# Grouped modulation matmuls and a reordered vector and scalar schedule in the first mixer of a two-block transformer kernel

### What is the reference?

```python
def even_mixer(t, layer_idx, w_in, ..., w_out, cos, sin):
    proj = t @ w_in
    y_a = diff_attention(proj[..., :3 * DIFF_WIDTH], ...)   # softmax(q1 k1) - lam * softmax(q2 k2), times v
    y_b = conformer_conv(proj[..., 3 * DIFF_WIDTH:], dw_w, dw_b, ln_g, ln_b)   # GLU, 31 taps, layer norm, SiLU
    return jnp.concatenate([y_a, y_b], axis=-1) @ w_out
...
    for l in range(DEPTH):
        mod = silu_c @ w_mod[l] + b_mod[l]
        mod_c = silu_cc @ w_mod[l] + b_mod[l]
```

### What was edited?

On TensorE the modulation chunks are taken out from among the convolution's matmuls: each portion of the convolution (12, 12, 12, 26 matmuls) now runs in one piece and its modulation chunks follow in one piece (4, 6, 6, 8, and 4 after the attention's output is turned, where it was 6, 6, 6, 8 and 2). The values `v0` are taken out of PSUM by VectorE instead of ScalarE. VectorE no longer waits for the low parts of `in0` before its convolution steps, runs them as 10, 6, 14, 4 and 28 instead of 14, 26, 4 and 18, and computes the angles ahead of the attention weights. ScalarE computes the step size and lambda exponentials later, 16 taps instead of 6 ahead of the softmax exponentials, and the sines right behind these; its separate SiLU on a spare element is gone, and it splits one more chunk of `out0` ahead of the convolution's SiLU.

```diff
--- before.py
+++ after.py
@@ -226,7 +226,7 @@
     w_in2, w_mod = a["w_in_2"], a["w_mod_2"]
     plan.gemm("in0", a["l0_w_in"], [512] * 5, at=[1536, 2048, 0, 512, 1024],
               modulated={n: (0, w_mod[0]) for n in range(1, 5)})
-    for name, n in (("mod0_scores", 6), ("mod0_rows", 6), ("mod0_turned", 6), ("mod0_values", 8), ("mod0_outputs", 2)):
+    for name, n in (("mod0_scores", 4), ("mod0_rows", 6), ("mod0_turned", 6), ("mod0_values", 8), ("mod0_outputs", 4)):
         plan.modulation(name, 0, w_mod[0], n)
     plan.gemm("out0", a["l0_w_out"], [512] * 2, halves=2)
     plan.modulation("mod0_norm", 0, w_mod[0], 4)
@@ -928,9 +928,6 @@
             taps(8, 16)
             in0_until(3, 1)
             evac_u(1)
-            nc.scalar.activation(dt, V_("log_dt"), ACT.Exp).then_inc(disc_a, 1)
-            act.wait_ge(lam_p, 2)
-            nc.scalar.activation(lamp, lamp, ACT.Exp).then_inc(lam_e, 1)
 
             def evac_qk0(b):
                 act.wait_ge(qk_tr, b + 1)
@@ -941,13 +938,12 @@
             evac_qk0(0)
             evac_qk0(1)
             in0_until(4, 3)
-            act.wait_ge(chunk_used, last_of("in0", 4))
-            for t, b in enumerate(pair_of("in0", 4)):
-                ins = nc.scalar.activation(v0[:, t, :], b[:, :], ACT.Copy, scale=back[:, t:t + 1])
-                step(ins) if t == 0 else ins.then_inc(evac, 1)
             evac_qk0(2)
             evac_qk0(3)
-            taps(16, 22)
+            nc.scalar.activation(dt, V_("log_dt"), ACT.Exp).then_inc(disc_a, 1)
+            act.wait_ge(lam_p, 2)
+            nc.scalar.activation(lamp, lamp, ACT.Exp).then_inc(lam_e, 1)
+            taps(16, 32)
             for qb in range(2):
                 act.wait_ge(max_done, qb + 1)
                 s, per = ((s0, 4), (s1, 2))[qb]
@@ -957,18 +953,18 @@
                     c = (i % per) * n
                     nc.scalar.activation(s[:, 2 * (i % DHEADS) + i // DHEADS, :], b[:, c:c + n], ACT.Exp, bias=mx0[:, 8 * qb + i:8 * qb + i + 1],
                                          accum_out=sm0[:, 8 * qb + i:8 * qb + i + 1]).then_inc(exp_done, 1)
+            act.wait_ge(disc_v, 1)
+            nc.scalar.activation(mag, t8a, ACT.Exp).then_inc(disc_a, 1)
+            nc.scalar.activation(sin_n, angle, ACT.Sin).then_inc(disc_a, 1)
+            nc.scalar.activation(sin_half, angle, ACT.Sin, scale=0.5).then_inc(disc_a, 1)
             act.wait_ge(wt_tr, 1)
             nc.scalar.activation(w0T, bank[4][:, :].rearrange("p (a b) -> p a b", a=DHEADS), ACT.Copy).then_inc(wt_ev, 1)
-            taps(22, 44)
+            taps(32, 44)
             act.wait_ge(wt_tr, 2)
             for b in range(2):
                 nc.scalar.activation(w1T[:, 4 * b:4 * b + 4, :], bank[b][:, :].rearrange("p (a b) -> p a b", a=4),
                                      ACT.Copy).then_inc(wt_ev, 1)
             taps(44, PE_TAPS)
-            act.wait_ge(disc_v, 1)
-            nc.scalar.activation(mag, t8a, ACT.Exp).then_inc(disc_a, 1)
-            nc.scalar.activation(sin_n, angle, ACT.Sin).then_inc(disc_a, 1)
-            nc.scalar.activation(sin_half, angle, ACT.Sin, scale=0.5).then_inc(disc_a, 1)
             for qb in range(2):
                 act.wait_ge(o_sq, qb + 1)
                 nc.scalar.activation(osd[:, 4 * qb:4 * qb + 4], osq[:, 4 * qb:4 * qb + 4], ACT.Sqrt, scale=1.0 / (2 * DH),
@@ -985,9 +981,7 @@
             nc.scalar.activation(scratch[:, 0:SEQ], scratch[:, SEQ:], ACT.Sqrt, bias=eps5).then_inc(conv_std, 1)
             for i, w in enumerate(("b_re", "b_im")):
                 act.dma_start(braw[i], a[w].rearrange("p (j c) -> p j c", j=SSM_J)).then_inc(b_in, 16)
-            settle()
-            step(nc.scalar.activation(spare, eps6, ACT.Silu))
-            hi_until(plan.first["out0"] + RING - 1)
+            hi_until(plan.first["out0"] + RING)
             act.wait_ge(conv_xc, 2)
             for c in range(CONV_T):
                 nc.scalar.activation(bank[2 + c // 2][:, SEQ * (c % 2):SEQ * (c % 2) + SEQ], yc[:, c, :], ACT.Silu,
@@ -1568,6 +1562,7 @@
 
             take_rotated(2, 0, back_q)
             take_rotated(3, DW, back)
+            take("in0", 4, lambda t, p: v.tensor_scalar(v0[:, t, :], p, back[:, t:t + 1], None, ALU.mult))
 
             conv_at = [0]
 
@@ -1604,8 +1599,7 @@
                     ins.then_inc(w_done, 1) if h == DHEADS - 1 else step(ins)
 
             dve.wait_ge(u_ev, 1)
-            dve.wait_ge(lo_ready, plan.split(plan.end("in0")))
-            conv(14)
+            conv(10)
             for qb in range(2):
                 dve.wait_ge(sc_done, qb + 1)
                 n, banks = ((P, (4, 5)), (SEQ, (0, 1, 2, 3)))[qb]
@@ -1619,15 +1613,16 @@
                     ins.then_inc(max_done, 1) if i == len(banks) - 1 else step(ins)
                 if qb == 0:
                     settle()
+            angles()
             dve.wait_ge(lam_e, 1)
             step(v.tensor_tensor(lam, lamp[:, 1:2], lamp[:, 0:1], ALU.subtract))
             settle()
             step(v.tensor_scalar(lam, lam, -0.2, None, ALU.add))
             settle()
             weights(0)
+            conv(6)
             weights(1)
-            angles()
-            conv(26)
+            conv(14)
             for qb in range(2):
                 dve.wait_ge(pv_done, qb + 1)
                 o = o0[:, qb, :].rearrange("p (h e) -> p h e", h=DHEADS)
@@ -2346,12 +2341,9 @@
                                  skip_group_check=True)
                 ins.then_inc(sc_done, 1)
 
-            def conv(first, last, mods):
-
-                j0, pieces = plan.first[mods], plan.end(mods) - plan.first[mods]
+            def conv(first, last):
+
                 for n in range(first, last):
-                    for j in range((n - first) * pieces // (last - first), (n + 1 - first) * pieces // (last - first)):
-                        mod_chunk(j0 + j)
                     w, c = divmod(n, 2)
                     pe.wait_ge(tap_set, n + 1)
                     ins = mm(scratch[:, SEQ * c:SEQ * c + SEQ], diagonal[n % 32], uT[:, 2 + c, w:w + SEQ], start=n == 0,
@@ -2359,17 +2351,20 @@
                     ins.then_inc(tap_used, 1)
 
             pe.wait_ge(u_ev, 2)
-            conv(0, 12, "mod0_scores")
+            conv(0, 12)
+            modulate("mod0_scores")
             pe.wait_ge(w_done, 1)
             for h in range(DHEADS):
                 ins = tr(bank[4][:, h * P:h * P + P], s0[:, 2 * h, :], ident)
             ins.then_inc(wt_tr, 1)
-            conv(12, 24, "mod0_rows")
+            conv(12, 24)
+            modulate("mod0_rows")
             pe.wait_ge(w_done, 2)
             for i in range(2 * DHEADS):
                 ins = tr(bank[i // 4][:, (i % 4) * P:(i % 4) * P + P], s1[:, 2 * (i // 2), (i % 2) * P:(i % 2) * P + P], ident)
             ins.then_inc(wt_tr, 1)
-            conv(24, 36, "mod0_turned")
+            conv(24, 36)
+            modulate("mod0_turned")
             for qb in range(2):
                 pe.wait_ge(wt_ev, (1, 3)[qb])
                 for h in range(DHEADS):
@@ -2378,7 +2373,8 @@
                         ins = mm(bank[2 + qb][:, h * P:h * P + P], w, v0[:, kc, h * P:h * P + P], start=kc == 0,
                                  stop=kc == qb, skip_group_check=True)
                 ins.then_inc(pv_done, 1)
-            conv(36, PE_TAPS, "mod0_values")
+            conv(36, PE_TAPS)
+            modulate("mod0_values")
             pe.wait_ge(o_norm, 2)
             for b in range(2):
                 turn(bank[4 + b], lambda i, t: o0[:, t, (2 * b + i) * P:(2 * b + i + 1) * P], o_tr)
```

### What did one profiled run look like?

One profiled execution on the slowest core, in us unless ns is written; L12 is line 12 of the kernel. 1 busy time (PEld: TensorE's weight loads), 2 busy tenths in 40 slices (PEclk: granted clock), 3 DMA queues, 4 the chain that ended last, 5 costly groups with the idle time before them and its releaser, 6 DMA issues.

```text
span 1929.3 us, 28052 instructions
## 1 busy us (share of the span) xinstructions
PE 1852.5 (96%) x9454; PEld 1466.9 (76%) x9454; DVE 728.7 (38%) x1316; ACT 940.6 (49%) x1472; POOL 1355.1 (70%) x778
## 2 busy tenths in 40 slices
PE   7998999999899999999999999999999899999997
PEld 5656788776678888777888877778887777778885
DVE  1385433377311134453111545451114546451112
ACT  5455544453544464555444555644445445654442
POOL 4506999540698869667888784569886884569883
PEclk9999999999999999999999999999999999999999
DMA  7777666568766545444765453337664453346651
GB/s 256 251 259 224 206 195 187 167 232 286 236 220 195 185 142 188 140 131 135 217 203 186 142 175 101 107 121 222 201 190 137 155 162 110 95 135 198 194 185 66
DMA packets 245992, 344.24 MB, mean 178 GB/s; under 512 B 20752, under 2 KB 140688, under 8 KB 245904
## 3 DMA queue, kind: packets, MB, share of 16 engines
q1 hardware_dynamic: 243760, 337.06, 54.8%
q10 hardware_dynamic: 2144, 6.03, 1.1%
HBM read 341.96 MB, written 1.05 MB: 178 GB/s over the span
## 4 chain that ended last, share of the span: by engine, by line
PE 88%; DVE 6%; ACT 3%; issue 1%; POOL 1%; DMA 1%; SPq 0%; ACTq 0%; DVEq 0%; POOLq 0%
PE bank L2097 24%; PE bank L2099 24%; PE bank L2098 24%; PE bank L2170 3%; PE bank L2654 2%; PE bank L2149 2%; PE bank L2681 2%; PE bank L2664 2%; PE bank L2357 2%; DVE X L1327 1%; PE bank L2181 1%; PE bank L2438 1%; DMA raw<-in_l_w_in 1%; PE bank L2584 1%; ACT wh L696 1%
## 5 line engine op out<-in xcount | busy, mean ns | idle before, releaser
L672 POOL TENSOR_TENSOR wl<-raw,wh 128x1024 fp32r<-128x1024 f32 x300 | 731.0, 2453 | 90.7 <-ACT wh L861 79.8
L2097 PE MATMUL bank<-wh,xh 128*128 128x512 f32 (+2 forms) x1746 | 694.8, 398 | 18.2 <-POOL wl L658 9.4
L2099 PE MATMUL bank<-wl,xh 128*128 128x512 f32 (+2 forms) x1746 | 675.4, 387 | 0.0
L2098 PE MATMUL bank<-wh,xl 128*128 128x512 f32 (+2 forms) x1746 | 675.1, 387 | 0.0
L657 POOL TENSOR_TENSOR wl<-raw,wh 128x512 fp32r<-128x512 f32 (+1 forms) x236 | 322.9, 1368 | 447.7 <-ACT wh L696 407.5
L861 ACT ACTIVATE wh<-raw 128x1024 fp32r<-128x1024 f32 x270 | 286.4, 1061 | 436.7 <-PE bank L2099 427.5
L2097 PEld LDWEIGHTS bank<-wh,xh 128*128 128x128 f32 x1746 | 330.9, 190 | 97.3 <-issue 20.2
L2099 PEld LDWEIGHTS bank<-wl,xh 128*128 128x128 f32 x1746 | 330.7, 189 | 68.1
L2098 PEld LDWEIGHTS bank<-wh,xl 128*128 128x128 f32 x1746 | 331.4, 190 | 61.9 <-issue 1.4
L696 ACT ACTIVATE wh<-raw 128x1024 fp32r<-128x1024 f32 (+2 forms) x268 | 275.5, 1050 | 178.0 <-PE bank L2099 133.5
L658 POOL TENSOR_TENSOR wl<-raw,wh 128x512 fp32r<-128x512 f32 (+1 forms) x236 | 314.2, 1331 | 0.0
(11 more groups left out here) (327 smaller groups left out, 1687.2 us busy)
## 6 DMA issues: line engine op xcount, KB each, us to landing
raw<-in_w_ffn_in SPq DMA_DIRECT2D x264, 256.0 KB, 2.9
raw<-in_w_in SPq DMA_DIRECT2D x224, 256.0 KB, 2.9
raw<-in_w_mod SPq DMA_DIRECT2D x192, 256.0 KB, 3.6
raw<-in_w_ffn_out SPq DMA_DIRECT2D x132, 256.0 KB, 2.9
raw<-in_l_w_gate SPq DMA_DIRECT2D x88, 256.0 KB, 3.6
raw<-in_l_w_up SPq DMA_DIRECT2D x88, 256.0 KB, 4.3
raw<-in_l_w_down SPq DMA_DIRECT2D x88, 256.0 KB, 3.0
raw<-in_l_w_in SPq DMA_DIRECT2D x48, 256.0 KB, 4.4
```

Of the source, the lines that this page charges most:

```text
L672: nc.gpsimd.tensor_tensor(wl[:, s, :], raw[:, s, :], words(wh)[:, s, :], ALU.subtract)\
L2097: mm(dst, x_hi, w_hi, start=first, stop=False, skip_group_check=True)
L2098: mm(dst, x_lo, w_hi, start=False, stop=False, skip_group_check=True)
L2099: return mm(dst, x_hi, w_lo, start=False, stop=last, skip_group_check=True)
```

### How fast was the old version?

| | |
|---|---|
| time | median 1930.42 us of 3 runs (1924.88 to 1931.06) |
| the profiled execution | time 1931.06 us, span 1929.3 us, mean granted TensorE clock 0.988 |
| busy share of the span | TensorE 96%, its weight loads 76%, ScalarE 49%, GpSimd 70%, VectorE 38% |
| chain that ended last | TensorE 88%, VectorE 6%, ScalarE 3% |
| the stage of the change | from about 91 us (end of `in0`) to about 177 us (end of `out0`) |
| a load of `w_mod` | 256 KB an issue, two issues a chunk, median 3.6 us from issue to landing |

### Faster or slower?

Slower: a run takes 0.69% more time than it did.

| | before | after |
|---|---|---|
| median | 1927.85 us of 4 runs (1924.88 to 1931.06) | 1942.04 us of 4 runs (1941.13 to 1942.68) |
| profiled execution: time, span | 1931.06, 1929.3 us | 1944.29, 1942.5 us |
| TensorE busy, clock | 96%, 0.988 | 95%, 0.983 |

The medians lie 14.2 us apart (0.74%), where 5 us were forecast; the estimated ratio is 1.0069, with a 95% interval of 1.0052 to 1.0087. Eight executions of the changed kernel on record, the profiled one among them, lie between 1937.96 and 1944.29 us, with the same median.

A forecast was written before the change was run, and what follows sets the result against it. TensorE, nearly gapless between input and output projection, was taken to bound the kernel: 7 us saved, mostly lost to a 6 us wait, variance 5 to 6 us late from the weight stream, 0.5 back; +5 us, 1935.5 us, range 1928.5 to 1941.

The forecast's parts named there:

- Some 22 changes of work go, 7 us less on TensorE, of which most is lost again at once: TensorE between input and output projection: grouping saves some 22 changes of about 0.33 us, 7 us, mostly lost at once.
- The first weights come at about 109.5 us, and TensorE waits 6 us: VectorE does values' copy, ten convolution steps and angles first; weights at about 109.5 instead of 102.5 us, TensorE waits 6.
- TensorE waits 6 us for the weights, and from there only the weight stream turns against it: TensorE, ready at about 103 us, waits 6 us for first attention weights; the rest of the loss is the weight stream.
- A 512 KB chunk takes 1.57 us to load, the last eight chunks start at 141 us, and the last load lands 12 us later: Twelve chunks wanted, ring holds six; 1.57 us each, last eight from 141, landing about 153, norm's mean about 4.5 us later.
- The first chunks of the output projection stand behind in the queue, which delays the variance by 5 to 6 us: Output projection's first chunks queue behind the last modulation chunks; the variance comes 5 to 6 us later.
- Splitting one chunk earlier gives back 0.5 us: The earlier split of one chunk gives back about 0.5 us.
- the sum of the forecast: All terms between the projections together: +5 us, about 1935.5 us.

### Why was the prediction wrong?

The changed kernel is slower by 14.2 us (1942.04 against 1927.85 us, ratio 1.0069), where about 5 us slower was forecast. Two things cause it. The larger is the grouping of the last eight modulation chunks: with four more behind them it asks for twelve 512 KB chunks nearly in a row of a ring of six. While the 26 convolution matmuls ahead of them run in one piece the ring fills and the DMA comes to a stop (2 GB/s from 138 to 143 us, 259 before); then TensorE waits for the loads (1.52, 2.08 and 0.65 us). With this one group put back among the convolution's matmuls, and nothing else, the kernel took 1935.79 us (ratio 1.0034), so it is worth about 7 us. The rest is the new order of VectorE and ScalarE: with the grouping undone altogether and this order kept, the kernel took 1935.26 us (ratio 1.0029). In the traces most of it comes from VectorE computing the angles ahead of the first attention weights: with the angles put behind the weights as well, TensorE's wait there fell from 3.18 to 0.22 us, and the stage (from the attention's scores to the first modulation chunk behind the output projection) from 6.0 to 1.1 us longer than in the kernel before. The median of that run is 1932.1 us (ratio 1.0022), and this gain in time is not resolved.

In the traces the two do more together than alone: the stage is 12.4 us longer with both, 6.0 us with the new order alone and 4.5 us with the grouping alone. With the grouping alone the kernel before took 1931.65 us (ratio 1.0013, interval 0.9998 to 1.0028), since the grouping shortens the path to the product with the values by 3.5 us. Under the new order the wait for the weights ends when VectorE is done, at 16.1 us after the scores began, grouped or not, and what the first group saves only lengthens the wait, from 3.18 to 5.93 us.

Step by step:

- *Some 22 changes of work go, 7 us less on TensorE, of which most is lost again at once.* Right in kind. With the grouping alone, 3.5 us are left by the start of the product with the values (0.9 us of it only because two chunks moved behind it), with 1.75 us of new waits for loads in that stretch; with the new order besides, nothing is left, and the product starts 4.2 us later after the scores than before. A change to and fro costs about 0.33 us in the trace before. The Trainium skill (TensorEngine Tiling (Array Packing), Key Properties) says that a change of the tiling mode drains TensorE. The trace agrees with such a cost: modulation matmuls use 32 columns of the array and convolution matmuls 128.
- *The first weights come at about 109.5 us, and TensorE waits 6 us.* Right: they came at 106.8 us in a trace whose scores began 2.7 us sooner, and the wait was 5.93 us.
- *TensorE waits 6 us for the weights, and from there only the weight stream turns against it.* This is the step that failed: the sum had the wait, but put the pace of TensorE behind it at full clock, so the low clock stood in the sum at nothing. Between 105 and 112 us the granted clock was 0.52, 1.2 instead of 2.4 GHz for nearly all of it, and eight convolution records took 3.62 us, where eight took 2.00 at full clock. With the idle time filled by unused matmuls and nothing else changed, the clock stayed at 1.00, the stretch from the first to the second transposes took 8.45 us instead of 11.06, and the stage was 2.7 us shorter. With the grouping undone, the same test made the way from the first transposes to the product with the values 20.94 us instead of 23.56. The Trainium skill (TensorE: Matmul & The Clock Gate, HAM oscillation) describes a like pattern: matmul groups with waits for loads between them, each group beginning at half rate. The trace agrees in part: half rate came behind the wait of 5.93 us for VectorE and behind that of 2.49 us for the first chunk of the output projection (0.50 from 160 to 163 us), but not behind the two waits of 0.6 us for loads between 120 and 130 us (1.00).
- *A 512 KB chunk takes 1.57 us to load, the last eight chunks start at 141 us, and the last load lands 12 us later.* The size of the burst was right (the last chunk is used 12.4 us after the first), though the DMA's rate was taken too low: at the 383 GB/s that it reached from 151 to 165 us a chunk takes 1.37 us. The start was not right: 142.61 us, or 145.3 us on the clock of the trace before, 4.3 us late. The low clock (2.6 us) and waits for loads already in the group of six chunks ahead of the product with the values (two of 0.6 us, which the forecast did not have) make up most of this. So the mean of the convolution's norm came 9.3 us later, not 4.5. These terms do not simply add: with the idle time filled, those waits grew to 1.80 us, and the mean came only 0.8 us sooner.
- *The first chunks of the output projection stand behind in the queue, which delays the variance by 5 to 6 us.* Right in kind, too small in size: the variance came 12.4 us later, and from the mean to the modulation behind the output projection it is 3.1 us more. The projection starts 1.7 us later after the mean than before, as it waits for its first chunk, and from there to the variance it takes 1.4 us more, as it begins at half clock too.
- *Splitting one chunk earlier gives back 0.5 us.* No run shows it: with the grouping undone and this split kept, the time from the mean to the end of the stage was 28.57 us against 28.61 before.

The parts of the stage add up to 12.4 us: 3.4 to the first transposes, 0.8 to the product with the values, 5.1 to the mean, 3.1 behind it. That is 7.4 us more than the sum of the forecast. The low clock behind the first wait is 2.7 us of this, by the test with the filled wait; the rest lies where TensorE waits for loads or begins again at half clock behind such a wait, so in the weight stream, which the forecast had too small; no run divides it further. Outside the stage, the trace after starts it 2.7 us sooner and takes 3.5 us longer behind it, within what one kernel's executions differ by.

That scatter also leaves open how much of the total each cause holds to better than about 2.5 us. With the angles moved back the stage was 1.1 us longer than before, the time 4.2 us (interval 1.5 to 6.9). The other 3 us go with a lower mean granted clock over the whole run: 0.987 in these 12 executions, 0.990 in the 23 of the kernel before beside them. Where in the run it was lower, and why, is not shown.

### What carries over to other kernels?

A stream of weights through a ring is smoothed by work that doesn't use it: six chunks of room are not enough if twelve are asked for in a row, even where the mean rate is met, and a full ring stops the loads while no chunk is used. So work that uses a chunk in 0.43 us belongs between work that uses none. And an idle time of TensorE is to be counted with the low clock that may follow it: here 3.18 us of waiting took 5.8, and waits of 0.6 us brought none. Before steps are saved on one engine, look at what the next handover waits for; if it is another engine, the saving only lengthens the wait.

### What was not expected of the hardware?

- Where the low clock falls differs between executions, also where TensorE's program is the same: the stretch from 27 to 34 us had a mean granted clock of 0.76 before and 1.00 after, and the scores began at 93.41 and 90.73 us. The kernel before took from 1923.62 to 1936.34 us in 23 executions on one chip, and time and clock go together: the mean granted clock was 0.993 in the shortest and 0.985 in the longest, and a straight line through all 23 gives 1.3 us for each 0.001 (an estimate). A difference of 2 us isn't resolved by some ten runs; the parts of a trace, each taken from its own start, showed it.
- A load took longer to land where loads were asked for in a burst. From 128 to 150 us before, with 19 loads of weights issued, the median was 3.0 us; in the burst from 140 to 156 us after, with 22 issued in the 12.4 us from 143.3 us on, it was 5.5 us. The DMA moved 383 GB/s from 151 to 165 us, more than the 335 GB/s to which the 302 GB/s at a share of 0.90 (107 to 127 us before) scale up. First the changed kernel, then the kernel before:

```profile
DMA to landing us min/median/max: 2.9/5.5/6.3
```

```profile
DMA to landing us min/median/max: 2.4/3.0/4.0
```
